# One decoder step: decode weights transposed between items, DRAM copies cut in runs of 8192 B and asked for sooner, id products of 12 columns

### What does this kernel compute?

```python
# mixer A, samples: forgetting attention over 2048 paged past rows (cache_k, cache_v) and the new one
# mixer B, samples: dilated window attention over a window buffer (8, 2048, 512) of keys and of values
return _combine_patterns(outs, lses).astype(q.dtype), ek[:, Sd:], ev[:, Sd:]   # the buffers, moved on by one row
...
# MoE: 64 experts of width 256, top 8 for each token, and a shared one
a = jax.nn.silu(jnp.einsum('td,edf->tef', xt, w_gate)) * jnp.einsum('td,edf->tef', xt, w_up)
return jnp.einsum('tef,efd->td', a * gt[..., None], w_down)
```

### Which lines change?

Four things change. The six transposes of each group's decode weights are done one at a time, those of the first group behind key items 2 to 7 of the second group, those of the second group behind every other value item of the first group, and the last two behind its last window item. A copy is cut into 16 x 31 runs of 8192 B and a second transfer of 16 runs of 8064 B, in place of 256 x 2 runs of 8188 B. The front's ten copies are each asked for one place sooner in the order of the works. In the experts, a unit of two parts gets its ids by one product per token tile with 12 columns over all 128 slots, of which VectorE then takes each part's own rows, in place of products of 6 columns over each band of 32 or 64 slots.

```diff
+def turned_after(i):
+
+    if (NCH + 2) + 2 <= i < (NCH + 2) + NCH:
+        return [(0, i - (NCH + 2) - 2)]
+    kind, g, n = ITEMS[i]
+    if kind == "v" and g == 0 and n % 2:
+        return [(1, n // 2)]
+    return [(1, 4), (1, 5)] if kind == "wv" and g == 0 and n == 1 else []
...
-COPY_AT = sorted([AT["qk", n] for n in range(4, 16, 2)] + [AT["v", 0], AT["v", 2], AT["vs", 0], AT["v", QB + 2]])
+RUN = 2048
+RUNS = (PAST - 1) * W // (16 * RUN)
+
+COPY_AT = sorted([AT["qk", n] for n in range(2, 16, 2)] + [AT["v", 0], AT["v", 2], AT["vs", 0]])
...
             def ids(j):
                 pe.wait_ge(oh_set, j + 1)
                 if j >= 1:
-                    pe.wait_ge(id_step, j)
+                    pe.wait_ge(id_step, SENT[j])
                 else:
                     pe.wait_ge(tables_moved, 4)
-                for p, first, n, _ in UNITS[j]:
-                    for of in bands(first, n):
-                        for t in range(TT):
-                            n_ = rows_of[t]
-                            last = mm(pb[5][of, 0:6], lhsT=oh[0:n_, t, of], rhs=comb[0:n_, t, p, :], start=(t == 0), stop=(t == QB))
+                p, q = UNITS[j][0][0], UNITS[j][-1][0]
+                to = pb[5][:, 0:6] if q == p else pb[5][:, 0:12].rearrange("p (a b) -> p a b", b=6)
+                for t in range(TT):
+                    n_ = rows_of[t]
+                    of = comb[0:n_, t, p, :] if q == p else comb[0:n_, t, p:q + 1:q - p, :]
+                    last = mm(to, lhsT=oh[0:n_, t, :], rhs=of, start=(t == 0), stop=(t == QB))
                 last.then_inc(id_ready, 1)
...
             def take_ids(j):
                 before_ = j - AHEAD
                 dve.wait_ge(id_ready, j + 1)
-                V.tensor_copy(idc[j % 2], pb[5][:, 0:6]).then_inc(id_step, 1)
-                dve.wait_ge(id_step, j + 1)
+                for i, (_, first, n, _) in enumerate(UNITS[j]):
+                    V.tensor_copy(idc[j % 2][first:first + n, :], pb[5][first:first + n, 6 * i:6 * i + 6]).then_inc(id_step, 1)
+                dve.wait_ge(id_step, SENT[j + 1])
...
         def copy_window(engine, n, done):
 
             name, out, b = ("win_k", "win_k_s", n) if n < NS else ("win_v", "win_v_s", n - NS)
-            to, of = (t.rearrange("r c -> (r c)").rearrange("(x y n) -> y x n", x=2, n=PAST - 1)
-                      for t in (O[out][b, 0:PAST - 1, :], I[name][b, 1:PAST, :]))
-            engine.dma_start(to, of).then_inc(done, 16)
+            to, of = (t.rearrange("r c -> (r c)") for t in (O[out][b, 0:PAST - 1, :], I[name][b, 1:PAST, :]))
+            cut = RUNS * 16 * RUN
+            engine.dma_start(to[0:cut].rearrange("(x y n) -> y x n", x=RUNS, y=16), of[0:cut].rearrange("(x y n) -> y x n", x=RUNS, y=16)
+                             ).then_inc(done, 16)
+            engine.dma_start(to[cut:].rearrange("(y n) -> y n", y=16), of[cut:].rearrange("(y n) -> y n", y=16)).then_inc(done, 16)
...
-            def turn_weights(g):
-                pe.wait_ge(pAB_ready, 2 * g + 1)
-                for q in range(4):
-                    pe.wait_ge(aux_free, AUX["turn", g, q])
+            def turn_weights(g, q):
+                pe.wait_ge(pAB_ready, 2 * g + 1 if q < 4 else 2 * g + 2)
+                pe.wait_ge(aux_free, AUX["turn", g, q])
+                if q < 4:
                     for j in range(4):
                         last = turn(pb[6][:, j * P:j * P + P], sA[g][:, (4 * q + j) * P:(4 * q + j + 1) * P], ident)
                     last.then_inc(aux_ready, 1)
...
                 if kind == "v" and n == 0:
-                    turn_weights(g)
+                    pe.wait_ge(aux_free, AUX["turn", g, 3] + 1)
+                if kind == "v" and n == NCH - 1:
                     pe.wait_ge(aux_free, AUX["turn", g, 5] + 1)
...
                         weigh_item(i)
+                    for g, q in turned_after(i):
+                        turn_weights(g, q)
```

More of the change, by code:

```diff
@@ L71, in aux_table @@
             kind, g, n = ITEMS[i]
-            if kind == "v" and n == 0:
-                for q in range(6):
-                    place["turn", g, q] = len(place)
             if kind == "k" or kind == "wk" and n == 1:
@@ L80, in aux_table @@
                 place["out", g, 1] = len(place)
+            for g, q in turned_after(i):
+                place["turn", g, q] = len(place)
     return place
@@ L850, in tensor_after @@
             pe.wait_ge(aT_set, NU)
-            pe.wait_ge(id_step, NU)
+            pe.wait_ge(id_step, NSENT)
             more = pe.value_load(over[0:1, 0:1], min_val=0, max_val=OVER)
@@ L1279, in vector_after @@
                         V.tensor_copy(idc[0], pb[5][:, 0:6]).then_inc(id_step, 1)
-                        dve.wait_ge(id_step, j + (NU + 1))
+                        dve.wait_ge(id_step, j + (NSENT + 1))
                         place_ids(idc[0], 0, j * 5 + (5 * NU + 3))
@@ L1534, in sync_after @@
                 sp.dma_start(O["y"][t * P:t * P + n_, :], x[0:n_, t, :]).then_inc(win_out, 16)
-            sp.wait_ge(win_out, 16 * (2 * NS + TT))
+            sp.wait_ge(win_out, 16 * (2 * 2 * NS + TT))
             sp.wait_ge(big_out, 16 * 10)
@@ L1943, in turn_weights @@
                     last.then_inc(aux_ready, 1)
[L1944 to L1950, removed]
+                elif q == 4:
+                    for j in range(3):
+                        turn(pb[6][:, j * P:j * P + P], sB[g][:, j * P:j * P + P], ident)
+                    turn(pb[6][0:NS, 3 * P:4 * P], sA[g][:, PAST:PAST + NS], ident).then_inc(aux_ready, 1)
+                else:
+                    turn(pb[6][0:NS, 0:P], sB[g][:, WK:WK + NS], ident).then_inc(aux_ready, 1)
             def weigh_item(i):
@@ L2224, in take_scores, with take_weights @@
                     V.reduce_max(dnm[:, g, 0:1], pm[:, g, :], AX.X, negate=True).then_inc(d_max, 1)
-            def take_weights(g):
-                for q in range(4):
-                    dve.wait_ge(aux_ready, SIGNALS["turn", g, q])
+            def take_weights(g, q):
+                dve.wait_ge(aux_ready, SIGNALS["turn", g, q])
+                if q < 4:
                     V.tensor_copy(pdA[q], pb[6][:, :]).then_inc(aux_free, 1)
[L2230 to L2234, removed]
+                elif q == 4:
+                    V.tensor_copy(pdB, pb[6][:, 0:3 * P])
+                    V.tensor_copy(pdo[0], pb[6][0:NS, 3 * P:4 * P]).then_inc(aux_free, 1)
+                else:
+                    V.tensor_copy(pdo[1], pb[6][0:NS, 0:P]).then_inc(aux_free, 1)
             def place_out(g, m):
@@ L2257, in _ @@
                         take_scores(i)
-                    elif kind == "v" and n == 0:
-                        take_weights(g)
                     elif kind == "v" and n == NCH - 1:
@@ L2263, in _ @@
                         place_out(g, 1)
+                    for g, q in turned_after(i):
+                        take_weights(g, q)
                 if k == STEPS + 2:
```

### What did one profiled run look like?

One profiled execution on the slowest core, in us unless ns is written; L12 is line 12 of the kernel. 1 busy time (PEld: TensorE's weight loads), 2 busy tenths in 40 slices (PEclk: granted clock), 3 DMA queues, 4 the chain that ended last, 5 costly groups with the idle time before them and its releaser, 6 DMA issues.

```text
span 1287.6 us, 21218 instructions
## 1 busy us (share of the span) xinstructions
PE 1138.2 (88%) x7512; PEld 563.3 (44%) x7512; DVE 557.6 (43%) x1582; ACT 238.5 (19%) x544; POOL 250.1 (19%) x296
## 2 busy tenths in 40 slices
PE   3999999977788787999989999988998989998992
PEld 1677875434453334445444434333333433333440
DVE  2446476134453333244754444434344334443435
ACT  2142343122343134013110101001000101000100
POOL 0200000042433230000012232322122212222221
PEclk9999999997898787999999999999899989999996
DMA  9979999999999989999789999999999999999965
GB/s 369 422 289 343 366 366 352 330 343 374 340 390 338 327 301 404 400 342 349 303 336 323 326 387 376 399 393 389 396 398 398 391 398 387 399 403 391 365 169 157
DMA packets 91420, 457.96 MB, mean 356 GB/s; under 512 B 14608, under 2 KB 15152, under 8 KB 74544
## 3 DMA queue, kind: packets, MB, share of 16 engines
q1 hardware_dynamic: 59568, 347.84, 69.2%
q0 software_dynamic: 27472, 81.48, 20.2%
q10 hardware_dynamic: 4272, 27.27, 6.1%
HBM read 432.02 MB, written 103.63 MB: 416 GB/s over the span
## 4 chain that ended last, share of the span: by engine, by line
PE 67%; DMA 16%; DVE 6%; SPq 5%; issue 4%; ACT 1%; POOLq 0%; DVEq 0%
PE banks L770 20%; PE banks L794 10%; PE banks L1801 7%; PE banks L603 4%; PE banks L1791 4%; DMA reg_w<-in_w_down 3%; DMA hT<-in_w_gate_up 3%; DMA reg_q<-in_w_gate_up 3%; PE banks L757 2%; PE banks L745 2%; PE banks L665 2%; DVE reg_s L2057 2%; DMA reg_q<-in_cache_k 2%; SPq L1627 2%; SPq L1628 2%
## 5 line engine op out<-in xcount | busy, mean ns | idle before, releaser
L770 PE MATMUL banks<-reg_q,reg_w 128*32 128x512 f32 (+2 forms) x896 | 204.9, 610 | 11.7 <-issue 8.9
L794 PE MATMUL banks<-reg_q,reg_w 128*32 128x512 f32 (+2 forms) x584 | 132.7, 621 | 5.6 <-issue 5.0
L1553 POOL DMA_INDIRECT routed_sum<-reg_w,sidx x76 | 108.4, 1427 | 147.7 <-DVE reg_w L1246 63.9
L1190 DVE SCALAR_TENSOR_TENSOR reg_w<-banks,small,reg_w 128x256 f32<-128x256 f32 x44 | 21.3, 483 | 254.0 <-ACT reg_w L1399 254.0
L1399 ACT ACTIVATE reg_w<-banks 128x256 f32<-128x256 f32 x44 | 16.9, 385 | 542.1 <-PE banks L770 542.1
L1549 POOL DMA_INDIRECT reg_w<-h_rows,gidx x44 | 46.2, 1050 | 364.0 <-DVE gidx L1151 345.4
L770 PEld LDWEIGHTS banks<-reg_q,reg_w 128*32 128x32 f32 (+2 forms) x896 | 67.6, 130 | 112.2 <-issue 110.8
L770 PE MATMUL banks<-spare,reg_w 128*32 128x512 f32 (+2 forms) x320 | 102.3, 605 | 2.0 <-issue 2.0
L770 PE MATMUL banks<-reg_s,reg_w 128*32 128x512 f32 (+1 forms) x384 | 88.0, 613 | 7.5 <-issue 7.2
L770 PE MATMUL banks<-hT,reg_w 128*32 128x512 f32 (+2 forms) x384 | 88.0, 613 | 7.2 <-issue 6.7
L1801 PE MATMUL banks<-hT,reg_q 128*128 128x260 f32 x384 | 88.3, 389 | 3.9 <-DVE spare L2023 2.3
(11 more groups left out here) (382 smaller groups left out, 1654.8 us busy)
## 6 DMA issues: line engine op xcount, KB each, us to landing
reg_q<-in_w_gate_up SPq DMA_DIRECT2D x33, 2048.0 KB, 34.4
reg_q<-in_w_down SPq DMA_DIRECT2D x33, 1024.0 KB, 33.0
out_win_k_s<-in_win_k SPq DMA_DIRECT2D x8, 4094.0 KB
out_win_v_s<-in_win_v ACTq DMA_DIRECT2D x6, 4094.0 KB
reg_w<-in_w_ada SPq DMA_DIRECT2D x11, 2048.0 KB, 12.4
hT<-in_w_gate_up SPq DMA_DIRECT2D x11, 2048.0 KB, 32.1
spare<-in_w_gate_up SPq DMA_DIRECT2D x10, 2048.0 KB, 36.1
reg_s<-in_w_gate_up SPq DMA_DIRECT2D x10, 2048.0 KB, 35.4
```

Source lines behind the costliest of these rows:

```text
L770: last = mm(pb[j % 2][of, :], lhsT=xT[:, j % 2, k, of], rhs=wgu[LOAD[p] % NBUF][:, k, :], start=(k == 0), stop=(k == KC - 1))
L794: last = mm(pb[6 + hh][of, :], lhsT=aT[:, j % 2, c, of], rhs=down_w(LOAD[p] % NBUF, c, hh), start=(c == 0), stop=(c == 1))
L1553: nc.gpsimd.indirect_dma_start(rsum[n], bass.IndirectOffsetOnAxis(ap=idx[0:of.stop - of.start, :], axis=0), y[of, u, :], None, bounds_chec ...
```

### What were the times without the change?

| | |
|---|---|
| time, median of 3 | 1298.18 us (1289.57 to 1298.71) |
| the profiled execution | 1289.25 us, span 1287.6 us |
| granted TensorE clock, mean | 0.946 of full speed |
| TensorE (PE) busy | 1138.2 us, 88% |
| VectorE (DVE) busy | 557.6 us, 43% |
| ScalarE (ACT) busy | 238.5 us, 19% |
| GpSimd (POOL) busy | 250.1 us, 19% |
| moved by DMA | 457.96 MB, mean 356 GB/s |
| chain that ended last | PE 67%, DMA 16%, DVE 6%, SyncE's queue 5%, issue 4% |

### What was expected?

The prediction took the DMA engines to bound most of the kernel; copy runs 8, earlier asking 5, spread turns 2 and id products 3 us sum to 18, so 1298 - 18 = 1280 us, range 1260 to 1298.

### What happened to the run time?

The kernel now needs 1.1% less time.

The changed kernel takes 1280.15 us (median; 1276.79 to 1280.94) beside 1293.88 us for the kernel before on the same chip: ratio 0.9889, 95% interval 0.9858 to 0.9920, so 14.4 us (0.0111 x 1293.88) with an interval of 10 to 18 us.

The account below looks back on a forecast made before the run.

Parts of the forecast that it names:

- the DMA engines set the pace: Whole kernel: the DMA engines bound most of it, busy share 1.02 from 180 to 230 us.
- the copies 13 us: Front and late copies: 8 us from runs of 8192 B and 5 us from asking one place sooner.
- the spread transposes 2: Attention, chain from 445.13 us: of 16 us of TensorE-VectorE ping-pong perhaps 6 go, counted as 2 us.
- the id products 3: Experts: id products fall from 1.15 to about 0.3 us in 24 units; 3 us counted on the total.
- pages limit attention: Attention: it waits for pages queued behind copies, 12.91 us for one landing, so the transposes' gain counts only 2 us.
- 8 us for runs of 8192 B: All sixteen copies: about 193 us would be 172 at 390 GB/s; 40% of the 21 us counted, on the path.
- 5 us from filling the stretch from 60 to 120 us: Front copies asked sooner fill DMA share 0.85: 9 us at most, back where first pages land, 5 counted.
- 23 us of TensorE's work gone: Experts' id products: full gain in 24 units and half of it in 8, about 23 us of TensorE.
- the experts wait for weights until 1151 us: Experts: weights set the pace until 1151 us; few id products are left from there, so only 3 us count.

### Why the total was right and most of its terms were not

The kernel was forecast at 1280 us, 18 us below 1298, and took 1280.15 us, 14.4 us below the kernel before on its chip. The direction, the range and the reason in general (the DMA engines set the pace) held. The split did not: the forecast gave the copies 13 us, the spread transposes 2 and the id products 3. The runs give the spread transposes about 10, the id products about 3, and the copies about 4. So the total came near by luck: 9 us too much for the copies and 8 us too little for the transposes nearly cancel. That the time itself fell on 1280 is luck once more, since the kernel before took 1293.88 us in this comparison and not 1298.

**The main cause is the spread transposes.** Put alone on the kernel before, they gave a ratio of 0.9923 (0.9899 to 0.9947), 9.9 us (7 to 13); with them alone put back into blocks, the changed kernel stood at 0.9973 in place of 0.9889, 10.9 us, with about 5 us either way. Two comparisons, one from each end, agree.

**The step that failed: that what the transposes free counts little, because pages limit attention.** The forecast saw two blocks of 8 us on TensorE, thought that 6 of 16 us would go, and wrote most of it off because pages limit the stage. It is just because pages limit the stage that the blocks cost so much. The ring of pages has four slots; a slot comes free only when TensorE has used an item, and SyncE and GpSimd ask for the next pages only then. While six transposes went back and forth between TensorE and VectorE, no item was used; once pages for the slots already free had been asked for, nothing more was, and the DMA engines ran dry. SyncE's page requests around the first block, in the kernel before (start us, us of issuing, what):

```profile
375.38 7.97 SPq L1628 DMA_DIRECT2D reg_w<-in_cache_v  x8
393.08 6.89 SPq L1628 DMA_DIRECT2D reg_q<-in_cache_v  x7
```

and in the changed kernel:

```profile
378.31 7.97 SPq L1644 DMA_DIRECT2D reg_w<-in_cache_v  x8
387.05 8.43 SPq L1644 DMA_DIRECT2D reg_q<-in_cache_v  x8
396.25 3.93 SPq L1644 DMA_DIRECT2D reg_w<-in_cache_v  x4
```

Before, SyncE issues nothing from 383.4 to 393.1 us, which is about the block's time (379.7 to 388.7 us) and the item after it; GpSimd, which asks for the other half of each item, issues nothing from 384.3 to 393.5 us. What ends the gap stands on the chain of the kernel before, the first half of the products behind the block and then the request:

```profile
388.66 3.69 PE banks L1968 x16
393.08 0.33 SPq L1628
```

Now the requests follow each other with gaps of under 1 us. The DMA engines show it. The windows of the kernel before:

```profile
384.00:394.00 10.00, 7.92 (x41) 2.73 (x41) 1.71 (x4) 0.00 (x0) 0.79 (x2) 0.54 0.72 269
270.00:500.00 230.00, 181.02 (x1790) 89.69 (x1790) 95.54 (x243) 70.79 (x211) 70.40 (x132) 0.87 0.95 350
```

and with the spread transposes alone:

```profile
384.00:394.00 10.00, 10.00 (x96) 4.54 (x96) 4.72 (x13) 6.36 (x16) 4.71 (x9) 1.00 1.03 386
270.00:500.00 230.00, 181.03 (x1816) 92.81 (x1814) 97.48 (x249) 74.46 (x219) 70.85 (x132) 0.90 0.99 361
```

The last two columns are the DMA share and GB/s: 0.72 against 1.03 beside the block, 350 against 361 GB/s over attention. The second block (445.1 to 453.2 us) leaves the same mark: from 440 to 460 us the share was 0.67 before and 0.88 with the spread transposes alone. Over the nine traces (the two kernels and seven variants between them), the three with blocks had 0.71 to 0.75 beside the first and 0.67 to 0.68 beside the second, the six without 0.98 to 1.03 and 0.83 to 0.97; over attention they moved 342 to 350 GB/s and 358 to 363. The same bytes at 350 in place of 361 GB/s are 7 us of 230, an estimate, and the two windows alone give as much: their shares fall short of 1 by 0.28 x 10 + 0.33 x 20 = 9.4 us before and by 0.12 x 20 = 2.4 us with the spread transposes. That is most of what was measured. Attention ended at 506.8 to 510.1 us in the three and at 498.8 to 503.4 us in five of the six; the sixth, with the spread transposes and the new id products, ended at 507.9 us though its share was 1.03 and 0.83 beside the two places, and no run shows why.

**It was not TensorE's own time.** A plainer story would be that the back and forth itself went away. It mostly did not. What TensorE waited for in attention, before (us in total, times, longest us; the transposes are L1942, L1947 and L1950):

```profile
PE banks L1926 <- DMA reg_q<-in_cache_k: 11.4, 4, 7.2
PE banks L1926 <- DMA reg_w<-in_cache_k: 7.4, 3, 4.0
PE banks L1968 <- DMA reg_w<-in_cache_v: 7.2, 2, 5.6
PE banks L1942 <- DVE hT L2229: 4.7, 6, 0.8
PE banks L1968 <- DMA reg_q<-in_cache_v: 4.2, 2, 2.9
...
PE banks L1947 <- DVE hT L2229: 1.7, 2, 0.9
PE banks L1950 <- DVE small L2232: 1.7, 2, 0.8
```

and after (the transposes are L1958, L1962 and L1965):

```profile
PE banks L1942 <- DMA reg_w<-in_cache_k: 7.5, 3, 3.4
PE banks L1984 <- DMA reg_q<-in_cache_v: 7.1, 3, 3.5
PE banks L1942 <- DMA reg_q<-in_cache_k: 6.8, 3, 2.7
...
PE banks L1984 <- DMA reg_w<-in_cache_v: 3.2, 2, 2.5
...
PE banks L1958 <- DVE reg_s L2227: 2.8, 4, 0.7
...
PE banks L1965 <- DVE small L2250: 0.9, 1, 0.9
...
PE banks L1965 <- DVE reg_s L2227: 0.7, 1, 0.7
PE banks L1962 <- DVE reg_s L2227: 0.7, 1, 0.7
...
PE banks L1958 <- DVE hT L2264: 0.6, 1, 0.6
PE banks L1962 <- DVE hT L2264: 0.6, 1, 0.6
```

The transposes' waits on VectorE go from 8.1 to 6.3 us, 1.8 us less. The waits for pages go from 30.2 to 24.6 us. A short wait that comes alone leaves the other slots of the ring in flight, six in a row let them run out; so the traces read, and no run changed the number of slots.

**The copies' runs: the transfer time was there, and the path was not.** The forecast took 8 us for runs of 8192 B, "on the path because the engines are full behind them". The six late copies' queue took 78.5 to 82.2 us in the four traces with 8188 B runs and 73.3 to 75.4 us in the five with 8192 B, about 1 us for each copy (25.2 of the queue's 27.27 MB are copies), so by estimate some 16 us of the 16 engines for all sixteen copies, twice what was forecast. The Trainium skill, "DMA: Bandwidth & Descriptors", section "How a descriptor splits into AXI transactions", says that a descriptor that does not start on a multiple of 256 B begins its first transaction at the boundary below, and fetches bytes that it does not use. The traces agree in direction. By that page a run of 8188 B that starts off a boundary touches 33 pieces of 256 B in place of 32, an estimate of 3%. The queue fell by 8% (80.6 to 74.4 us, means), so that count is not all of it; the new order of the runs, which changed with them, was not tried by itself. But with only the runs put back to 8188 B the changed kernel took 0.9902 in place of 0.9889, which is nothing within the intervals. A part of the freed time lies where nothing waits behind it: from 600 to 650 us, behind the late copies, the DMA share fell from 0.84 to 0.69, and with the old runs put back it was 0.84 again (0.77 to 0.87 in the four traces with the old runs, 0.68 to 0.76 in the five with the new).

**Asked sooner: a loose stretch moved, not filled.** The forecast took 5 us from filling the stretch from 60 to 120 us, where the DMA share was 0.85, to come back where the first pages land. That stretch did fill, and the one from 230 to 270 us fell from 0.99 to 0.78: 0.35 x 25 us lost from 60 to 85 us before, 0.22 x 40 us after, 8.8 us each. In these kernels no page fills that hole: three of the ring's four slots have been asked for by then, and the fourth, whose buffer still holds weights of the last projection, is asked for at 268.8 us before and 269.1 after, as those products end (268.1 and 268.3 us). With the old places put back, the kernel took 0.9879, no slower. Together, alone on the kernel before, the copies' two parts gave 0.9970 (0.9946 to 0.9994), 3.9 us with 0.8 to 7.0 us; where those sit, the trace of that kernel does not show. From the other end, with both parts taken out of the changed kernel, it stood at 0.9938 in place of 0.9889, 6.3 us with about 5 us either way. Each part alone could be taken out at no cost beyond the intervals, both together could not: whether either one covers for the other is open.

**The id products: right in size, in another place.** Forecast: 23 us of TensorE's work gone (its own working, 0.85 us in 24 units and half of that in 8, makes 23.8), and 3 us at the end, because the experts wait for weights until 1151 us and few id products are left from there. TensorE's busy time in the whole run fell from 1138.2 to 1114.6 us. The experts' stage took 602.3 to 603.2 us in the four traces with the old products and 599.0 to 600.4 us in the five with the new ones, 3.1 us by the means, whatever the copies did. But the 3 us do not lie behind that wait. The chain around it, before (down products, and those that the late weights let start):

```profile
1106.65 3.62 PE banks L794 x32
...
1151.72 4.97 PE banks L794 x32
```

and after:

```profile
1095.67 3.61 PE banks L807 x32
...
1142.46 4.98 PE banks L807 x32
```

From the first expert product to the down products of this unit it took 493.6 to 494.8 us in the four traces with the old id products and 490.4 to 491.7 us in the five with the new. From there to the last down product it took 107.5 to 109.6 and 108.2 to 109.2 us, so nothing was gained behind the wait. In between stand SyncE's request and the transfer: it is asked for when the down products of the first line end, and shorter id products ahead of them bring the request forward. The timed ratios alone would leave it open: taking the new products out of the changed kernel cost 0.0055, adding them to the spread transposes raised the ratio by 0.0015, each with an interval of about 0.004.

The terms as measured add to 9.9 + 3.1 + 3.9 = 16.9 us against 14.4 us in one piece; the difference is within the intervals.

### What carries over to other kernels?

In a stage that a ring of buffers feeds, a block of other work on the engine that frees the slots costs the transfer time that it starves, not the engine time that it takes: ask how long the ring can stay ahead, and put such work in pieces between items. Look for it in the requests (a gap in the queue's issues) and in the DMA share of short windows, since the share of the whole stage (0.95) hides a hole of 0.72. Of a transfer made shorter, or asked for sooner, ask what stands behind it in the queue at that time; here the next request waited for a buffer, and the DMA engines stood partly idle in its place. Where an engine's work gets shorter in a stage that waits for transfers, ask what asks for the transfer: here the gain came ahead of the wait, through an earlier request.

### What was not expected of the hardware?

Beside the block of transposes the granted TensorE clock was 0.54 from 384 to 394 us, most of it the lower of its two levels (1.2 and 2.4 GHz), where TensorE had alternated between transposes of 0.66 us and waits of 0.78 us; it was 1.00 in the same window with the transposes spread. The first 32 value products behind the block took 5.91 us in that trace, where later ones took 1.92 us for 16, so the block also cost about 2 us of slower products. How much of the 10 us that is was not measured by itself. The clock of the stage as a whole does not follow the gain: from 270 to 500 us it was 0.86 to 0.87 in the three traces with blocks and 0.86 to 0.90 in the six without.
